# Seven half-size products for six up units instead of three, with three low quarters of a pair on VectorE

### Which function is being tuned?

```python
D_MODEL, SEQ, DEPTH = 1024, 512, 2
D_FF = ((8 * D_MODEL // 3 + 255) // 256) * 256      # 2816

def swiglu(h, w_gate, w_up, w_down):
    return (jax.nn.silu(h @ w_gate) * (h @ w_up)) @ w_down
...
for i in range(DEPTH):
    ...
    h = rms_norm(x, ffn_norm[i])
    x = x + swiglu(h, ffn_w_gate[i], ffn_w_up[i], ffn_w_down[i])
```

### What was edited?

`BOTH` goes from three pairs to six, 3 to 8. In each of them VectorE, not GpSimd, makes the low part of vS1 and v22, and of quarter 12 of the pair that follows, counted by a semaphore of its own; the other lows stay on GpSimd. All waits on a low quarter become waits on the semaphore of the engine that makes it. The core of the diff:

```diff
-BOTH = (3, 5, 7)
+BOTH = (3, 4, 5, 6, 7, 8)
...
+VECTOR_LOWS = [(_i, _name) for _i, _name in ORDER if _i in BOTH and _name in ("vS1", "v22") or _i - 1 in BOTH and _name == "12"]
...
+def lows_through(i, name):
+
+    done = ORDER[:turn_at(i, name) + 1]
+    by_vector = len([turn for turn in done if turn in VECTOR_LOWS])
+    return len(done) - by_vector, by_vector
...
+        def lowered(j, i, name):
+
+            pooled, by_vector = lows_through(i, name)
+            if (i, name) in VECTOR_LOWS:
+                return late("v_lo", len(VECTOR_LOWS) * j + by_vector)
+            return late("q_lo", (QUARTERS - len(VECTOR_LOWS)) * j + pooled)
...
+        def all_lowered(j, i, name):
+
+            pooled, by_vector = lows_through(i, name)
+            waits = [late("q_lo", (QUARTERS - len(VECTOR_LOWS)) * j + pooled)]
+            if len(VECTOR_LOWS) * j + by_vector:
+                waits.append(late("v_lo", len(VECTOR_LOWS) * j + by_vector))
+            return waits
...
                     if s and i in BOTH:
-                        return [late("q_lo", turned_by(j, i, "v22")), late("s_made", 4 * summed_units(j, i, True) + 4)]
+                        return all_lowered(j, i, "v22") + [late("s_made", 4 * summed_units(j, i, True) + 4)]
...
                 for i in range(FIRST_SEVEN, LAST_SEVEN + 1):
                     for name in turns(i):
-                        turn_low(j, i, name)
+                        if (i, name) not in VECTOR_LOWS:
+                            turn_low(j, i, name)
...
+                def turn_low(i, name):
+
+                    dve.wait_ge(*late("q_hi", turned_by(j, i, name)))
+                    tt(v3(slot(wlo, j, i, name), 4), source(j, i, name), v3(slot(whi, j, i, name), 4).bitcast(F32),
+                       ALU.subtract).then_inc(L("v_lo"), 1)
+
                 def both_sevens(i):
 
                     first_up_sums(i)
                     block(i, 0, 0, 0, bank[2], "12")
                     last_up_sums(i)
                     block(i, 1, 1, 2, bank[1], "S1")
+                    turn_low(i, "vS1")
                     block(i, 1, 0, 2, bank[3], "22")
+                    turn_low(i, "v22")
                     first_sums(i + 1)
                     scaled(i, 1, 3)
                     block(i, 0, 1, 1, bank[1], "S4")
                     scaled(i, 0, 4)
                     last_sums(i + 1)
                     up_block(i, 1, 1, 2, bank[5], "vS1")
+                    turn_low(i + 1, "12")
                     up_block(i, 0, 0, 0, bank[6], "v12")
                     up_block(i, 1, 0, 2, bank[7], "v22")
                     up_product(i, 1, 3)
...
                 def quarter(dst, i, name, moving, first, width, last=True):
 
-                    pe.wait_ge(*late("q_lo", turned_by(j, i, name)))
+                    pe.wait_ge(*lowered(j, i, name))
```

More of the change, by code:

```diff
@@ L176 @@
          "c_made": ("w0_hi", 1), "xg_made": ("cu_edge", 1), "t_made": ("rb_one", 1), "t_hi": ("toe_mm", 2), "t_lo": ("y_ready", 8),
-         "f_hi": ("x_in0", 16), "f_lo0": ("x_in1", 16), "f_lo1": ("x_in2", 16)}
+         "f_hi": ("x_in0", 16), "f_lo0": ("x_in1", 16), "f_lo1": ("x_in2", 16), "v_lo": ("vec_turned", 4)}
 STAGES = ["conv", "ffn0", "attn", "ffn1", "mid", "ssd", "gla", "end"]
@@ L699, in read @@
                     if s and i in BOTH:
-                        return [late("q_lo", turned_by(j, i, "v22")), late("s_made", 4 * summed_units(j, i, True) + 4)]
+                        return all_lowered(j, i, "v22") + [late("s_made", 4 * summed_units(j, i, True) + 4)]
                     if s:
-                        return [late("q_lo", turned_by(j, i, "u3"))]
-                    return [late("q_lo", turned_by(j, i, "22")), late("s_made", 4 * summed_units(j, i) + 4)]
+                        return all_lowered(j, i, "u3")
+                    return all_lowered(j, i, "22") + [late("s_made", 4 * summed_units(j, i) + 4)]
                 for i in range(FT // 2):
@@ L1935, in first_sums @@
                     if i > FIRST_SEVEN:
-                        dve.wait_ge(*late("q_lo", turned_by(j, i - 1, "S2")))
+                        dve.wait_ge(*lowered(j, i - 1, "S2"))
                     tt(source(j, i, "S1"), raw_quarter(0, 1, 0), raw_quarter(0, 1, 1), ALU.add).then_inc(L("s_made"), 1)
@@ L1944, in first_up_sums @@
                     if i > BOTH[0]:
-                        dve.wait_ge(*late("q_lo", turned_by(j, max(k for k in BOTH if k < i), "vS4")))
+                        dve.wait_ge(*lowered(j, max(k for k in BOTH if k < i), "vS4"))
                     tt(source(j, i, "vS1"), raw_quarter(1, 1, 0), raw_quarter(1, 1, 1), ALU.add).then_inc(L("s_made"), 1)
@@ L1952, in last_up_sums @@
                     dve.wait_ge(*late("s_made", s0 + 2))
-                    dve.wait_ge(*late("q_lo", turned_by(j, i, "v11")))
+                    dve.wait_ge(*lowered(j, i, "v11"))
                     tt(source(j, i, "vS2"), source(j, i, "vS1"), raw_quarter(1, 0, 0), ALU.subtract).then_inc(L("s_made"), 1)
@@ L1978, in last_sums @@
                     if i > FIRST_SEVEN:
-                        dve.wait_ge(*late("q_lo", turned_by(j, i - 1, "S1")))
+                        dve.wait_ge(*lowered(j, i - 1, "S1"))
                     tt(source(j, i, "S2"), source(j, i, "S1"), raw_quarter(0, 0, 0), ALU.subtract).then_inc(L("s_made"), 1)
@@ L1982, in last_sums @@
                     if i > FIRST_SEVEN:
-                        dve.wait_ge(*late("q_lo", turned_by(j, i - 1, "S4")))
+                        dve.wait_ge(*lowered(j, i - 1, "S4"))
                     tt(source(j, i, "S4"), raw_quarter(0, 0, 1), source(j, i, "S2"), ALU.subtract).then_inc(L("s_made"), 1)
```

### What did one profiled run look like?

One profiled execution on the slowest core, in us unless ns is written; L12 is line 12 of the kernel. 1 busy time (PEld: TensorE's weight loads), 2 busy tenths in 40 slices (PEclk: granted clock), 3 DMA queues, 4 the chain that ended last, 5 costly groups with the idle time before them and its releaser, 6 DMA issues.

```text
span 2012.7 us, 27974 instructions
## 1 busy us (share of the span) xinstructions
PE 1994.2 (99%) x10644; PEld 1672.5 (83%) x10644; DVE 1053.4 (52%) x1576; ACT 958.9 (48%) x1641; POOL 1199.7 (60%) x955
## 2 busy tenths in 40 slices
PE   9999999999999999999999999999999999999998
PEld 7888899988877788899888779988897887777787
DVE  3184677642144436587632388778875244443321
ACT  4124445622244446355523386677675335554543
POOL 4445888875542225889865568788886442423342
PEclk9999999999999999999999999999999999999999
DMA  5233332333433312323333343434433421212131
GB/s 172 85 103 98 102 105 85 110 90 93 120 102 87 94 51 84 105 85 105 107 93 100 104 126 109 126 105 111 129 96 85 107 89 63 65 62 84 42 105 63
DMA packets 259573, 193.66 MB, mean 96 GB/s; under 512 B 9555, under 2 KB 247431, under 8 KB 259448
## 3 DMA queue, kind: packets, MB, share of 16 engines
q1 hardware_dynamic: 256188, 190.67, 31.8%
q10 hardware_dynamic: 3260, 1.28, 0.3%
HBM read 189.66 MB, written 2.27 MB: 95 GB/s over the span
## 4 chain that ended last, share of the span: by engine, by line
PE 57%; issue 23%; POOL 15%; ACT 2%; DVE 2%; DMA 1%; POOLq 0%; SPq 0%; ACTq 0%; DVEq 0%
POOL wlo L813 13%; PE bank L2624 12%; PE bank L2625 12%; PE bank L2626 12%; PE bank L2850 5%; PE bank L2851 5%; PE bank L2852 5%; PE bank L3232 1%; PE bank L3228 1%; PE bank L3196 1%; POOL f0aLo L849 1%; DMA rows<-cums 1%; DVE xc L2207 1%; POOL wlo L882 0%; DVE xC L2207 0%
## 5 line engine op out<-in xcount | busy, mean ns | idle before, releaser
L813 POOL TENSOR_TENSOR wlo<-raw,whi 128x512 fp32r<-128x512 f32 (+1 forms) x532 | 673.3, 1297 | 696.4 <-ACT whi L971 682.8
L971 ACT ACTIVATE whi<-raw 128x2048 fp32r<-128x2048 f32 (+1 forms) x131 | 233.0, 1779 | 306.9 <-PE bank L2626 298.2
L2624 PE MATMUL bank<-hHi,whi 128*128 128x512 f32 (+1 forms) x880 | 349.7, 397 | 1.0 <-DVE hLo L2535 0.9
L2626 PE MATMUL bank<-hHi,wlo 128*128 128x512 f32 (+1 forms) x880 | 341.5, 388 | 0.0
L2625 PE MATMUL bank<-hLo,whi 128*128 128x512 f32 (+1 forms) x880 | 341.2, 388 | 0.0
L2624 PE MATMUL bank<-whi,hHi 128*128 128x256 f32 (+1 forms) x640 | 219.3, 343 | 0.4 <-issue 0.3
L2626 PE MATMUL bank<-whi,hLo 128*128 128x256 f32 (+1 forms) x640 | 208.5, 326 | 0.0
L2625 PE MATMUL bank<-wlo,hHi 128*128 128x256 f32 (+1 forms) x640 | 208.3, 325 | 0.0
L834 POOL TENSOR_TENSOR wlo<-raw,whi 128x512 fp32r<-128x512 f32 x134 | 196.0, 1489 | 17.3 <-ACT whi L1138 17.3
L2624 PEld LDWEIGHTS bank<-hHi,whi 128*128 128x128 f32 x880 | 165.3, 188 | 40.8 <-issue 5.1
L2626 PEld LDWEIGHTS bank<-hHi,wlo 128*128 128x128 f32 x880 | 165.3, 188 | 34.7
(11 more groups left out here) (490 smaller groups left out, 4408.9 us busy)
## 6 DMA issues: line engine op xcount, KB each, us to landing
raw<-in_ssd_w_in SPq DMA_DIRECT2D x48, 512.0 KB, 5.0
raw<-in_ffn_w_gate SPq DMA_DIRECT2D x44, 512.0 KB, 4.8
raw<-in_ffn_w_up SPq DMA_DIRECT2D x44, 512.0 KB, 4.8
raw<-in_gla_w_in SPq DMA_DIRECT2D x40, 512.0 KB, 4.5
rows<-cums SPq DMA_DIRECT2D x64, 256.0 KB, 5.5
raw<-in_ffn_w_down SPq DMA_DIRECT2D x32, 384.0 KB, 3.4
raw<-in_attn_w_qkv SPq DMA_DIRECT2D x24, 512.0 KB, 4.3
raw<-in_conv_w_in SPq DMA_DIRECT2D x23, 512.0 KB, 4.4
```

What stands on the lines that cost most here:

```text
L813: ins = pool.tensor_tensor(wlo[s][:, part], raw[s][:, part], whi[s][:, part].bitcast(F32), ALU.subtract)
L971: act.activation(whi[s][:, 0:w], raw[s][:, 0:w], ACT.Copy).then_inc(w_hi, 1)
L2624: pe.matmul(dst, hi1, hi2, start=first, stop=False)
L2626: return pe.matmul(dst, lo1, hi2, start=False, stop=last)
```

### How fast was the old version?

| | before |
|---|---|
| median of 3 runs | 2014.88 us (2014.4 to 2015.42) |
| span of the profiled execution | 2012.7 us |
| TensorE busy | 1994.2 us (99%) |
| VectorE busy | 1053.4 us (52%) |
| ScalarE busy | 958.9 us (48%) |
| GpSimd busy | 1199.7 us (60%) |
| mean granted TensorE clock | 0.999 |

### Faster or slower?

Run time went up by 1.1%.

| | before | after |
|---|---|---|
| median time | 2014.64 us (4 runs) | 2037.27 us (4 runs) |
| ratio | | 1.0112, 95% interval 1.0098 to 1.0126 |
| span of the profiled execution | 2012.7 us | 2035.4 us |
| TensorE, busy | 1994.2 us | 1994.5 us |
| VectorE, busy | 1053.4 us | 1126.3 us |

A forecast was written before the change was run, and what follows sets the result against it. TensorE bounds the feed-forward stages before; after, VectorE needs 9.2 us too many per layer, 3.6 us unseen, 5.6 us waited, less 2.5 us saved: 3.1 us a layer, 6.2 us in all, so 2021 us, range 2009.5 to 2031.

The forecast's parts named there:

- What is saved: Pairs 4, 6 and 8 of both layers become the shorter kind: 6 x 0.84 = 5.0 us less if TensorE stays fed.
- Who binds: In the six seven-product pairs VectorE needs more time than TensorE, 130.2 against 121.0 us; slower had a chance of 0.54.
- some easing: GpSimd drops from fourteen lows to eleven a pair, so contention eases: VectorE's 22.3 us a pair taken as 21.7 us.
- the forecast's 21.7 us: Estimate of what one seven-product pair asks of VectorE, with three lows at 1.2 us each and eased contention.
- taking that busy time for the length of a pair: Six pairs counted at VectorE's 21.7 us, 130.2 us against TensorE's 121.0 us: 9.2 us too many.
- the 6.2 us of the forecast: Predicted lengthening of the whole program, from 3.1 us in each layer.
- 3.1 us by the forecast: Net loss of a layer: TensorE waits 5.6 us, less the 2.5 us saved.
- the low quarter of vS2: Low fed by VectorE's sums, ready at 304.92 us, wanted at 308.5 us; beyond that room TensorE waits 5.6 us.
- 3.6 us of room: Lateness that can be lost unseen before the low of vS2 is wanted, set against 9.2 us too many.

### Why the change is slower, and where the forecast was wrong

The main cause: with seven products for the up unit in six pairs running, VectorE and GpSimd together no longer get through their additions that read two operands from SBUF in the 20.16 us that TensorE leaves them. A pair takes 23.0 us. With GpSimd's subtractions at half width, and VectorE's instructions the same, it takes 20.2 us and the program 2009.56 us, against 2037.27 us.

- **What is saved.** The forecast read 20.16 us for a pair with seven products and 21.00 us for the other kind, 5.0 us for six pairs. Right: the run with GpSimd's subtractions at half width showed the full saving, 4.8 us under the kernel before.
- **Who binds.** The forecast named VectorE, because the cheaper pair between two expensive ones vanishes and three low quarters (lows) come on top. Right for this kernel: VectorE is the engine that TensorE waits for. That it is the lack of the pause is shown by the run that had the three lows on VectorE but only pairs 3, 5 and 7 with seven products: VectorE took 23.25 us through such a pair, and the program 2014.62 us, nothing lost. What the forecast did not see is that GpSimd reaches its limit too as soon as the lows go back to it (last point).
- **VectorE's busy time in a pair.** 18.66 us before, 3.6 us for three lows, less some easing, made the forecast's 21.7 us. Measured 21.8 us; the lows took 0.74 + 1.22 + 1.80 = 3.76 us in pair 4. Right.
- **The step that failed: taking that busy time for the length of a pair.** The pair took 23.03 us, 1.2 us more than VectorE's work in it. 0.82 us of that is a wait inside VectorE's own order: its sum vS2, of quarters of the up unit's weights, goes to ScalarE, which rounds vS2 and vS1 before it copies the block that VectorE needs next. The rest, 0.4 us, are the gaps between instructions. Both had stood in the trace before: pair 5 had 18.66 us of work in 22.36 us, and a wait of 1.10 us for the same copy, of which only the last 0.17 us were ScalarE's wait for TensorE (the two lines below). The forecast counted all such time as spare time that a late VectorE would fill. The waits that end by TensorE's work do vanish when VectorE is late, in pair 5 those of 0.68, 0.67 and 1.01 us; this one comes from VectorE's own instruction, and stays. (23.03 - 21.7) x 12 pairs = 16 us, and with the 6.2 us of the forecast that is 22.2 us, against 22.6 us measured. A layer was to lose 3.1 us by the forecast and lost 11.3 us.

```profile
304.65 0.42 DVE L1991 TENSOR_TENSOR f0sil<-f0kept,bank 128x256 f32<-128x256 f32 x1 [1.10 <-ACT f0kept L991]
...
304.23 0.38 ACT L991 ACTIVATE f0kept<-bank 128x256 f32<-128x256 f32 x1 [0.17 <-PE bank L2852]
```

- **Where TensorE waits.** The forecast looked for it at the low quarter of vS2, with 3.6 us of room. Wrong: in the pairs TensorE never waited for a low. It waited for the additions that combine blocks ahead of S4 and vS4, 13.5 us a layer. That the room came out as forecast is luck, as it was read at another place: 6 x (23.03 - 20.16) = 17.2 us of lateness, less 13.5 us of waits, leaves 3.7 us.
- **Which share the lows have.** Left out altogether they give back 24.8 us (2012.48 us). Put back on GpSimd they give back nothing (2037.16 us): VectorE then had three instructions less and was busy 21.1 to 21.8 us all the same, and GpSimd, busy for 21.56 us of a period of 22.90 us, had no more room than VectorE. So the division of the lows, the half of the change that was to relieve GpSimd, was neither the fault nor a help here; it is their number, fourteen in each of six pairs in a row, that is too large for both engines together.

The mechanism behind the last point is seen in single instructions. A sum of 512 columns out of SBUF took 0.68 us with GpSimd idle or at half width and 1.78 us while GpSimd worked; one of 256 columns with an operand in PSUM took 0.42 us in either case. GpSimd's subtraction took 1.29 us by itself and 1.74 us when a VectorE addition came between:

```profile
262.03 1.29 POOL L857 TENSOR_TENSOR wlo<-raw,whi 128x512 fp32r<-128x512 f32 x1 [2.89 <-ACT whi L1162]
...
280.72 1.74 POOL L857 TENSOR_TENSOR wlo<-f0wsum,whi 128x512 fp32r<-128x512 f32 x1
```

The second of them ends at 282.46 us. VectorE's addition that started at 281.24 us, while it ran, ends at 283.01 us, 0.55 us behind it, and takes 1.77 us. The Trainium skill, "SBUF — State Buffer", section "SBUF: two separate sides", says that a VectorE instruction with two SBUF inputs and a GpSimd instruction reading SBUF take an exclusive lock on shared ports, and that the loser waits for the whole instruction of the other. The trace agrees: an addition that meets a running subtraction ends only behind it and grows by 1.1 us, a little under the subtraction's 1.29 us; a subtraction that an addition comes before grows by 0.45 us, under the addition's 0.68 us.

### What carries over to other kernels?

When two engines contend for the same access, moving an instruction from one to the other may relieve neither: look at the work of both together, and at how much each is stretched by the other (0.68 to 1.78 us here). Three of fourteen subtractions on one engine or the other made no difference in this kernel; that was measured for one division only. When an engine becomes the limit, its period is its busy time plus the waits that lead back to its own instructions; follow each wait in its queue to the source, and count as spare only those that end by the engine that bound before. A load that fits on average because a cheaper stage follows each dear one, as in pairs 3, 5 and 7, doesn't fit once the dear ones stand next to each other.

### What did the runs show of the hardware?

With GpSimd's subtractions at half width VectorE's busy time in a pair fell from 21.8 to 15.7 us for the same instructions, and most of its SBUF additions went at 0.68 us, the speed with GpSimd idle.

In the run with six pairs and all lows on GpSimd TensorE's granted clock fell in three stretches of the two layers, each time right behind a wait of 2.5 us for VectorE. The first of these waits, and the window behind it:

```profile
309.73 0.19 PEld L2885 LDWEIGHTS bank<-hHi,whi 128*128 128x128 f32 x1 [2.53 <-DVE f0sil L2015]
...
309.80:313.30 3.50, 3.50 (x18) 3.50 (x19) 3.50 (x4) 2.40 (x5) 3.50 (x3) 0.53 0.00 0
```

The clock of 0.53 is close to the lower of its two levels (1.2 of 2.4 GHz); the period of GpSimd that held this stretch was 0.5 us longer than its neighbours. Three other waits of 2.52 us in the same run, which ended at 356.00, 378.90 and 959.21 us, were followed by a granted clock of 1.00. In the kernel after the change, where the longest wait was 1.5 us, the mean clock stayed at 0.999.
